# Splitting the first unit's low weight part in four pieces, and refining the first norm's root before the second adaLN copy

### Which function is being tuned?

```python
def _rmsnorm(x, g):
    y = x * lax.rsqrt(jnp.mean(x * x, axis=-1, keepdims=True) + EPS)
    return y * g

def _layer(x, c, ...):
    shift1, scale1, gate1, shift2, scale2, gate2 = jnp.split(jax.nn.silu(c) @ w_ada + b_ada, 6, axis=-1)
    h = _rmsnorm(x, norm1_g) * (1 + scale1[:, None]) + shift1[:, None]
    gq, gk, gv, gr, glr, aq, ak, av, ga, gb = jnp.split(h @ w_in, SPLIT_IDX, axis=-1)
    # gated linear attention, dilated window attention, gates, output projection,
    # second norm, convolutional FFN, final norm: not touched
```

### Which lines change?

VectorE refines the root (`root_dve`: a reciprocal and a Newton step) before the copy of the second adaLN unit, not after it. The low part of the first unit is made in four subtractions of 128x512, one before the low activations of each pair; piece `j` holds the weight blocks that `dense(2j)` and `dense(2j+1)` read. TensorE's own wait for `lo_ready` goes, as the activation tiles' semaphore now comes after the piece. `lo_ready` is raised only with the fourth piece.

```diff
             dve.wait_ge(s("head_act"), 2)
             mean_dve(dve, ss, tok1)
+            root_dve(dve, 0, tok1)
             ada_dve(dve, 1, ada1)
-            root_dve(dve, 0, tok1)
             ada_turn_dve(dve, 0)
             ada_turn_dve(dve, 1)
...
                 normed(j)
                 if j < 3:
                     ada_dve(dve, 2 * j + 2, ada1)
+                split_lo(dve, 0, j, 4)
                 low(2 * j)
-                if j == 0:
-                    split_lo(dve, 0)
                 if j < 3:
                     ada_dve(dve, 2 * j + 3, ada1)
                     ada_turn_dve(dve, 2 * j + 2)
...
                 if j == 1:
                     pe.wait_ge(s("vec_ready"), 2)
-                    pe.wait_ge(lo_ready, 1)
                 dense(2 * j - 2)
```

### Where does the old version spend its time?

One profiled execution on the slowest core, in us unless ns is written; L12 is line 12 of the kernel. 1 busy time (PEld: TensorE's weight loads), 2 busy tenths in 40 slices (PEclk: granted clock), 3 DMA queues, 4 the chain that ended last, 5 costly groups with the idle time before them and its releaser, 6 DMA issues. The chain is left out here.

```text
span 1239.2 us, 23104 instructions
## 1 busy us (share of the span) xinstructions
PE 1189.5 (96%) x9681; PEld 1118.6 (90%) x9681; DVE 618.4 (50%) x1002; ACT 446.9 (36%) x655; POOL 107.2 (9%) x189
## 2 busy tenths in 40 slices
PE   5899999999999999999999899999999999999998
PEld 4788998978899998998987799999999999999997
DVE  3623125554425544376486366548655655643333
ACT  3264233453444432342443353224333333322122
POOL 0000001111011000201310011000110110110000
PEclk9899999999999999999999899998999999999999
DMA  9664449754364232514546478613887887257661
GB/s 292 180 236 156 140 123 356 269 185 172 107 191 147 86 109 72 189 35 137 171 165 219 150 230 297 204 35 101 285 290 242 281 293 239 81 184 239 223 223 69
DMA packets 166016, 229.39 MB, mean 185 GB/s; under 512 B 7644, under 2 KB 148342, under 8 KB 164636
## 3 DMA queue, kind: packets, MB, share of 16 engines
q1 hardware_dynamic: 148704, 123.68, 32.7%
q10 hardware_dynamic: 1700, 54.60, 12.2%
q0 software_dynamic: 15536, 50.01, 11.9%
HBM read 204.58 MB, written 81.87 MB: 231 GB/s over the span
## 5 line engine op out<-in xcount | busy, mean ns | idle before, releaser
L378 PE MATMUL ps<-actH,whi 128*128 128x260 f32 x2064 | 433.7, 291 | 10.8 <-PEq L1848 3.4
L378 PE MATMUL ps<-actH,wlo 128*128 128x260 f32 x2064 | 417.8, 284 | 0.0
L378 PE MATMUL ps<-actL,whi 128*128 128x260 f32 x2064 | 417.5, 284 | 0.0
L378 PEld LDWEIGHTS ps<-actH,whi 128*128 128x128 f32 x2064 | 319.7, 190 | 32.0 <-issue 24.8
L378 PEld LDWEIGHTS ps<-actL,whi 128*128 128x128 f32 x2064 | 320.7, 190 | 0.0
L378 PEld LDWEIGHTS ps<-actH,wlo 128*128 128x128 f32 x2064 | 320.6, 190 | 0.0
L362 DVE TENSOR_TENSOR wlo<-wraw,whi 128x512 fp32r<-128x512 f32 (+2 forms) x98 | 141.7, 1457 | 145.1 <-ACT whi L349 144.7
L349 ACT ACTIVATE whi<-wraw 128x512 fp32r<-128x512 f32 (+2 forms) x98 | 119.8, 1242 | 126.3 <-PE ps L378 80.7
L433 ACT ACTIVATE arena<-ps 128x520 f32<-128x520 f32 x74 | 44.4, 600 | 198.9 <-PE ps L378 178.7
L378 PE MATMUL ps<-gH,whi 128*128 128x260 f32 x352 | 71.1, 283 | 0.0
L378 PE MATMUL ps<-gH,wlo 128*128 128x260 f32 x352 | 70.8, 282 | 0.0
(11 more groups left out here) (337 smaller groups left out, 1372.4 us busy)
## 6 DMA issues: line engine op xcount, KB each, us to landing
wraw<-in_w_in SPq DMA_DIRECT2D x38, 1024.0 KB, 5.4
out_win_s<-in_cache_win ACTq DMA_DIRECT2D x16, 2046.0 KB
wraw<-in_w_up SPq DMA_DIRECT2D x44, 512.0 KB, 6.1
out_win_s<-in_cache_win ACTq DMA_DIRECT2D x8, 2044.0 KB
wraw<-in_w_ada SPq DMA_DIRECT2D x14, 1024.0 KB, 5.8
arena<-in_w_ada SPq DMA_DIRECT2D x10, 1024.0 KB, 12.0
raw_gates<-arena SPq DMA_DIRECT2D x24, 260.0 KB, 7.0
arena<-raw_gates POOLq DMA_DIRECT2D x24, 260.0 KB, 4.6
```

The lines of the kernel that those rows point to most:

```text
L378: last = pe.matmul(ps[:, 2 * (n % 2) + a, 0:HT], wt, X[:, k0 + j, a * HT:a * HT + HT], start=begin and j == 0 and wt is hi and X is H, sto ...
```

### How fast was the old version?

| what | value |
|---|---|
| time, median of 3 runs | 1239.72 us (1239.12 to 1240.85) |
| the profiled execution: time, span | 1241.03 us, 1239.2 us |
| TensorE busy / VectorE busy / ScalarE busy | 96% / 50% / 36% of the span |
| TensorE granted clock, 24 to 26 us, 26 to 38 us, 38 to 40 us, 40 to 54 us | 0.76, 0.50, 0.83, 1.00 |
| TensorE granted clock, 54 to 56 us, 56 to 58 us, 58 to 60 us, 60 to 90 us | 0.94, 0.50, 0.71, 1.00 |
| adaLN unit of 1024 KB into a raw slot, median from issue to landing | 5.8 us |
| TensorE idle in the opening, released by VectorE's low activations | 2.0 us in one wait |

### What happened to the run time?

About level: a run takes 0.22% less time than it did.

| | median | lowest to highest, executions |
|---|---|---|
| before | 1239.34 us | 1235.84 to 1241.49, 19 |
| after | 1237.1 us | 1232.5 to 1240.7, 19 |

The medians differ by 2.2 us; the ratio is 0.9978, 95% interval 0.9968 to 0.9988. The profiled execution of after took 1236.59 us, its span is 1234.9 us.

What follows compares the result with a forecast made beforehand. TensorE, busy for 96% of the span, was taken as the bound, with a VectorE-TensorE hand-over in the opening. Terms -0.6 - 0.2 + 0.4 = -0.4 us gave 1239.2 us, range 1237.2 to 1241.0.

Steps and rivals of the forecast that it cites:

- an earlier rise of the clock: Opening: TensorE's clock rising earlier than 38 us could add a microsecond or two; faster by over 0.2% had chance 0.10.
- The root's 0.6 us: Second adaLN copy: root refined in VectorE's idle stretch, so the turn and what follows, up to the last pair, come 0.6 us earlier.
- The pieces' 0.2 us ahead of the first product: First product: taking most of the whole low-weight subtraction away from ahead of it saves an estimated 0.2 us beyond the root.
- The pieces' price of 0.4 us at the last pair: Last pair: a piece of about 0.65 us fills VectorE's 0.23 us gap, delaying the low activations by about 0.4 us.
- The feared late adaLN load: Load waits for fourth piece, shares queue; in the slower case (0.06) TensorE waits some 3 us more near 68, about 1243 us.

Runs made afterwards that it cites:

- the cut kernel before: Kernel before, ended after the adaLN and projection units that follow the opening, everything behind left out; 175.62 us on average.

### Why was the prediction wrong?

**What failed.** The prediction priced every step at the clock that the profile before showed, low from 26 to 38 us, and left an earlier rise of the clock out of the sum, as an aside worth a microsecond or two. It arrived at 0.4 us less and called that no change. (From 1239.72 us that is 1239.3, not the 1239.2 that it states.) Measured were 2.2 us less (ratio 0.9978, 0.9968 to 0.9988), and 1237.1 us lies 0.1 us below its range. The main cause is that TensorE's granted clock is higher in more executions of the changed kernel. Averaged over the whole kernel it was 0.985 or more in 5 of 55 executions before and in 16 of 31 after (on the one chip that ran both, 5 of 35 and 6 of 12); those took 1237.1 and 1235.0 us on average, the others 1239.6 and 1239.0. In kernels cut off behind the opening, the mean clock was 0.951 in all 10 executions with the root refined after the copy, and 0.97 to 0.99 in 9 of 21 with the root ahead of it; with both parts of the change those executions took 173.5 us, the others 175.4 and the cut kernel before 175.6.

**How the order reaches the clock** is shown only in part. TensorE idled 0.87 us near 25 us, waiting for a turn that stood behind the root's four small steps. With the root first it idled 0.36 us. With the old order, and nothing put into the idle time, all four profiles have the clock at 0.50 until 37 to 40 us. With the root first it was back at 1.00 by 30 us in two profiles of cut kernels, and low until 37 to 40 us in the other four, among them both profiles of the whole changed kernel, though TensorE idled the same 0.36 us in all six. Five unused transposes put into the idle time, with no other change, left 0.28 us of it and gave a higher mean clock in 3 of 5 executions, which speaks for the idle time as a part of the cause; the cut kernel before was not timed on the chip where they ran. They bought no time (175.6 us against 175.2 in the other two executions): the clock fell while TensorE waited for the low weights. Where exactly the clock falls and rises in a given execution stays open.

**The root's 0.6 us** was right in size up to the first product: TensorE's wait fell by 0.51 us, and in the whole kernel the first product came 1.0 us earlier, against 0.6 + 0.2 forecast for root and pieces. At the low clock little of it is seen at the end: counted from the second adaLN unit's product, the cut kernel ends 0.2 us earlier with the root alone (151.11 us against 151.28, one profile each).

**The pieces' 0.2 us ahead of the first product** was right only at the low clock, where TensorE reaches the first product as the whole low part is being finished; there the pieces alone brought it 0.14 us forward (11.53 us after the second adaLN unit's product, against 11.67). At the high clock, with the root moved and the low part still whole, TensorE idled 1.29 us for it. With the pieces that wait is gone, and the last pair's product came 4.0 us earlier than in the cut kernel before, against 2.7 us with the root alone.

**The pieces' price of 0.4 us at the last pair** was nearly right: the wait there grew from 2.02 to 2.31 us. With the pieces alone the cut kernel took 176.4 us against 175.6, slower. With both parts at the low clock it took 175.4, but that difference of 0.2 us has two standard errors of 0.8; the profiles, 151.07 us against 151.28, also give 0.2 by order alone, as small as forecast.

**The feared late adaLN load** cost nothing that the runs show. Issued at 55.10 us, it is in time for its use at 66.25. The next projection unit's weights took no longer for it: ScalarE began to round them 6.15 us after their load was issued (57.64 to 63.79), against 6.56 before (57.48 to 64.04). In the cut execution at the high clock TensorE does wait 2.18 us for that unit and its clock falls there, but these weights, too, took 6.30 us (6.20 in the cut kernel before): TensorE arrives early.

**What stays open.** The cut kernels account for 0.9 us of the 2.2 (two standard errors of 1.0), and no profile of the whole changed kernel has the early rise, so where in it the rest of the higher clock lies is not shown. The difference between the two whole profiles, 4.3 us, is no measure of the change: it lies in low clock stretches near 486, 629 and 830 us, and a second profile of the unchanged kernel had the clock up near the first two while a second one of the changed kernel had it low. The Trainium skill, "TensorE: Matmul & The Clock Gate", section "What's actually happening", says that the monitor's window runs freely and isn't reset by a kernel's start, so that one kernel shows different numbers of slow matmuls from run to run. The traces agree that the low stretches differ from run to run: from 484 to 490 us the mean clock was 0.72 in one execution of the unchanged program and 1.00 in another, with spans of 1239.2 and 1234.4 us. What sets it they do not show.

### What carries over to other kernels?

When TensorE's clock is low in the stretch that a change touches, price the change at both clocks, and give the case in which the clock stays up a chance of its own: in the cut kernel here it was worth 1.7 to 1.9 us in about 4 of 10 executions, beside about 0.2 us by order. Look for small steps that hold up a turn of TensorE while their own engine was idle before: moving them here went with the higher clock. A wait that is hidden at the low clock (the undivided low part) shows at the high one. Compare two whole profiles only after a second profile of the same kernel has shown what executions differ by, and cut the kernel down to the stage in question when the rest scatters more than the effect.

### What did the runs show of the hardware?

The unchanged program's time scattered from 1235.7 to 1243.2 us over 55 executions, and its mean granted clock from 0.976 to 0.987. In the opening the clock's stretch at 0.50 lasted 13.65 us in eight profiles of both orders, wherever between 23.4 and 26.2 us it began, and 3.4 us in the two profiles of cut kernels with the root first and a higher mean clock; TensorE's idle time ahead of the second turn was 0.36 us in both kinds. In the cut kernel, moving the root forward, with half a microsecond less of that idle time, changed the mean clock from 0.951 in all 10 executions to 0.97 or more in 9 of 21. The extra transposes show that a clock kept up is not time gained: in their profile TensorE idled 1.87 and 1.29 us for lack of input, and the products began at half clock all the same.
